# Moving the low-part subtraction of the retention state from VectorE to GpSimd, and the query's to the end of the tile before

### What is the reference?

```python
def step(r, qkv):
    qc, kc, vc = qkv
    qf, kf, vf = qc.astype(F32), kc.astype(F32), vc.astype(F32)
    s = jnp.einsum('bihd,bjhd->bhij', qf, kf) * intra[None]
    o = jnp.einsum('bhij,bjhe->bihe', s, vf)
    o = o + jnp.einsum('bihd,bhde->bihe', qf, r) * q_dec
    r = r * c_dec + jnp.einsum('bjhd,bjhe->bhde', kf * k_dec, vf)
    return r, o.astype(vc.dtype)
...
q, k, v, g = jnp.split(h @ w_in, [RET_QK_W, 2 * RET_QK_W, 2 * RET_QK_W + RET_VW], axis=-1)
...
o, r = retention_scan(q, k, v, r0)
o = head_norm(o, gn_g.reshape(RET_HEADS, RET_DV)).reshape(b, L, RET_VW) * jax.nn.silu(g)
return x + gate[:, None, :] * (o @ w_out), r
```

### What does the change do?

`state_low` moves from VectorE's program to GpSimd's: it is issued there for tile t ahead of the multiply with the gate of the same tile. `query_low` stays on VectorE, but is issued at the end of tile t for tile t + 1, ahead of the last head's second `half_low` and of the split of the weights, instead of behind the strips' update of tile t + 1. The semaphores and their counts are the same.

```diff
@@ gpsimd @@
+            def state_low(h, c):
+
+                pool.wait_ge(hi_made, 14 * h + 2 * c + 1)
+                pool.tensor_tensor(state_lo[:, :, :], state[:, :, :], state_hi[:, :, :].bitcast(F32), ALU.subtract).then_inc(state_split, 1)
+
             for sem_, count in pr.intake_free:
                 pool.wait_ge(sem_, count)
             load_v(0)
@@ gpsimd @@
                     if t < PT and PT * h + t + 1 < RH * PT:
                         load_v(PT * h + t + 1)
+                    if t + 1 < PT:
+                        state_low(h, t)
                     pool.wait_ge(g_evac, n + 1)
                     pool.wait_ge(o_scaled, n + 1)
                     pool.tensor_tensor(o_t, o_t, g_t[:, :], ALU.mult).then_inc(gated, 1)
@@ vector @@
-            def state_low(h, c):
-
-                dve.wait_ge(hi_made, 14 * h + 2 * c + 1)
-                dve.tensor_tensor(state_lo[:, :, :], state[:, :, :], state_hi[:, :, :].bitcast(F32), ALU.subtract).then_inc(state_split, 1)
-
@@ vector @@
                     if t == 1:
                         decay(h, SELF)
-                    if 0 < t < PT:
-                        query_low(h, t)
-                        state_low(h, t - 1)
                     if h == RH - 1:
                         half_low(t, 0)
                     statistics(h, t)
@@ vector @@
                     if t + 1 < PT:
                         decay(h, t + 1)
                     coefficients(n)
+                    if t + 1 < PT:
+                        query_low(h, t + 1)
                     if h == RH - 1:
                         half_low(t, 1)
```

### What did one profiled run look like?

How to read it: one execution, slowest core, us unless ns; L and a number is a source line. 1 busy time by engine, 2 the same in 40 slices (tenths; PEclk the granted TensorE clock), 3 DMA queues, 4 the chain that set the end, 5 groups by cost and what they waited for, 6 DMA issues and landing times.

```text
span 1746.8 us, 22716 instructions
## 1 busy us (share of the span) xinstructions
PE 1676.6 (96%) x8641; PEld 1355.8 (78%) x8641; DVE 805.5 (46%) x1644; ACT 594.9 (34%) x982; POOL 381.8 (22%) x501
## 2 busy tenths in 40 slices
PE   3999999999989999999989999999999999999998
PEld 2899997777866767767668888888788876888987
DVE  4664442212145565556553333665554106655442
ACT  4221121111134545545540223533322116444442
POOL 2111112111123334333222223514210000110000
PEclk7999999999999999999999999999999999999999
DMA  9544545553456766577664312221323726443201
GB/s 303 183 146 172 190 142 199 174 214 132 148 166 202 233 186 221 184 223 224 206 223 131 104 53 72 109 97 62 104 83 101 207 90 189 144 116 103 73 25 37
DMA packets 147438, 260.77 MB, mean 149 GB/s; under 512 B 17124, under 2 KB 70528, under 8 KB 147331
## 3 DMA queue, kind: packets, MB, share of 16 engines
q1 hardware_dynamic: 114546, 167.23, 30.6%
q0 software_dynamic: 32784, 92.08, 15.3%
HBM read 178.83 MB, written 80.43 MB: 148 GB/s over the span
## 4 chain that ended last, share of the span: by engine, by line
PE 83%; DVE 6%; ACT 3%; issue 3%; POOL 1%; DMA 1%; SPq 0%; DVEq 0%; POOLq 0%; ACTq 0%
PE trunk_ps L1112 34%; PE in_ps_o L537 12%; PE in_ps_o L533 11%; PE tail_ps L2047 6%; PE tail_ps L2038 4%; PE tail_ps L2005 3%; PE trunk_ps L1138 2%; PE trunk_ps L1154 2%; PE tail_ps L2015 2%; DVE room L1552 1%; PE tail_ps L1973 1%; PE in_ps_o L558 1%; PE trunk_ps L1148 1%; POOL room L1424 1%; PE trunk_ps L1214 1%
## 5 line engine op out<-in xcount | busy, mean ns | idle before, releaser
L1112 PE MATMUL trunk_ps<-w_hi,hT_hi 128*128 128x512 f32 x1008 | 405.3, 402 | 0.6 <-DVE w_lo L210 0.6
L1112 PE MATMUL trunk_ps<-w_hi,hT_lo 128*128 128x512 f32 x1008 | 400.1, 397 | 0.0
L1112 PE MATMUL trunk_ps<-w_lo,hT_hi 128*128 128x512 f32 x1008 | 398.2, 395 | 0.0
L1112 PEld LDWEIGHTS trunk_ps<-w_hi,hT_hi 128*128 128x128 f32 x1008 | 189.9, 188 | 57.1 <-issue 13.2
L1112 PEld LDWEIGHTS trunk_ps<-w_hi,hT_lo 128*128 128x128 f32 x1008 | 189.8, 188 | 46.1
L1112 PEld LDWEIGHTS trunk_ps<-w_lo,hT_hi 128*128 128x128 f32 x1008 | 190.0, 188 | 45.1 <-issue 0.7
L210 DVE TENSOR_TENSOR w_lo<-w_raw,w_hi 128x1024 fp32r<-128x1024 f32 x76 | 93.7, 1234 | 125.9 <-ACT w_hi L198 120.4
L533 PE MATMUL in_ps_o<-hT_hi,w_hi 128*128 128x384 f32 x384 | 130.6, 340 | 0.4 <-DVE hT_lo L664 0.4
L533 PE MATMUL in_ps_o<-hT_hi,w_lo 128*128 128x384 f32 x384 | 129.1, 336 | 0.0
L533 PE MATMUL in_ps_o<-hT_lo,w_hi 128*128 128x384 f32 x384 | 129.0, 336 | 0.0
L537 PE MATMUL in_ps_o<-w_hi,hT_hi 128*128 128x512 f32 x288 | 114.4, 397 | 0.0
(11 more groups left out here) (262 smaller groups left out, 3042.5 us busy)
## 6 DMA issues: line engine op xcount, KB each, us to landing
w_raw<-in_a_w_in SPq DMA_DIRECT2D x96, 256.0 KB, 3.1
room<-in_state_ret SPq DMA_DIRECT2D x64, 256.0 KB, 4.4
out_state_sample<-room POOLq DMA_DIRECT2D x64, 256.0 KB, 3.3
room<-in_b_ada_w SPq DMA_DIRECT2D x24, 512.0 KB, 6.7
scratch_qkT<-room POOLq DMA_DIRECT2D x48, 192.0 KB, 2.2
scratch_v_hi<-room POOLq DMA_DIRECT2D x36, 256.0 KB, 2.6
scratch_v_lo<-room POOLq DMA_DIRECT2D x36, 256.0 KB, 3.1
room<-scratch_qkT SPq DMA_DIRECT2D x36, 256.0 KB, 4.8
```

What stands on the lines that cost most here:

```text
L1112: ins = pe.matmul(ps[:, bank, :], h[:, k, t * P:(t + 1) * P], w[:, (C0 + j) % 2, k, :], start=k + m == 0, stop=k == KT - 1 and m == 2)
```

### What were the times without the change?

| | |
|---|---|
| time, median of 3 runs | 1746.24 us (1745.23 to 1748.68) |
| profiled execution | time 1748.68 us, span 1746.8 us |
| TensorE matmul busy | 1676.6 us (96%) |
| VectorE busy | 805.5 us (46%) |
| ScalarE busy | 594.9 us (34%) |
| GpSimd busy | 381.8 us (22%) |
| chain that ended last | PE 83%, DVE 6%, ACT 3%, issue 3%, POOL 1%, DMA 1% |

### What happened to the run time?

The kernel now needs 3.2% more time.

The kernel became slower: 1802.66 us (median of 4 runs, 1796.74 to 1810.36) against 1745.81 us before, a ratio of 1.0325 (95% interval 1.0284 to 1.0366). The span of the profiled execution is 1798.5 us, 51.7 us more than before. First the same two views as in the earlier trace rows.

A forecast was written before the change was run, and what follows sets the result against it. The prediction took TensorE to bound the retention stage, so only its waits count. The terms -2 + 2 + 4.5 + 0.8 made about +5 us, giving 1751.2 us, between 1745.0 and 1757.0.

The forecast's parts named there:

- the sign: Whole kernel: slower, by about +5 us; chances slower 0.53, within 0.2% 0.37, faster by over 0.2% 0.10.
- GpSimd's subtraction: Retention stage: the moved subtraction was to take about 2.48 us on GpSimd against 1.22 us on VectorE.
- The 34 us of subtractions that leave VectorE: Retention stage: this work runs beside TensorE, busy about 95% of the time, so only TensorE's waits count.
- The 2.1 us of waits for `state_lo`: Tiles with t = 1: four TensorE waits that the change can take away, -2 us.
- The tiles with t = 3, 5 and 7 of the first three heads: Nine tiles without strips: the subtraction exceeds the 2.55 us slack, late by about 0.2 us each, +2 us.
- the strips were to wait for the second `half_low`: Last head: second `half_low` behind `query_low` holds back the strips; other waits swallow most of it, +0.8 us.
- The gating multiply, Silu and `half_low` of the last head: Last head, t = 1, 3, 5, 7: chain moves some 3.4 us, delaying second half's transposes about 1.8 us; +4.5 us.

### Why the prediction had the sign right and the size wrong

The main cause: VectorE's subtractions with both inputs in SBUF were held by GpSimd's subtraction and gating multiply, which read SBUF at the same time. `query_low`, the subtraction of the query's low part that stayed on VectorE, went from 438 to 2401 ns, 28 times, and the split of the weights from 1305 to 2097 ns. With GpSimd's subtraction replaced by fills in the same place and of about the same length the two took 425 and 1303 ns, and the kernel 1754.7 us instead of 1802.7 us. So 48 of the 57 us hang on the subtraction as against fills, which read nothing; they are another kind of operation too, and no run separates the two. The Trainium skill, "SBUF — State Buffer", section "Who interferes with whom", states the hold as a rule: a DVE instruction with two SBUF inputs contends with a GpSimd instruction that reads SBUF, not with one that only writes it. The traces agree: a subtraction that began 0.25 us into GpSimd's 2.39 us ended 0.28 us after it, one beside the fills took 0.42 us, and `half_low`, with one input in PSUM, took its usual 0.68 us inside GpSimd's multiply.

- GpSimd's subtraction was put at about 2.48 us. That held: 2373 ns. On VectorE it had been 1215 ns. The Trainium skill, "GPSIMD Engine Reference", section 4.1 "Engine selection", puts two-input operations at about twice VectorE's time, and the trace agrees with 1.95.
- The 34 us of subtractions that leave VectorE were said to run beside TensorE, so that only TensorE's waits count. That held, but the price list behind it left all other operations of VectorE at their old length. This is the step that failed. VectorE gave away 34.0 us and its busy time rose by 35 us, since a held instruction counts as busy.
- The trace of the kernel before had the hold in small. Three of its twelve splits of the weights in this stage began inside GpSimd's gating multiply; each took 1.54 us and ended 1.08 us after the multiply, while the other nine took 1.23 us:

```profile
785.39 1.28 POOL L1472 TENSOR_TENSOR room<-room 128x512 f32<-128x512 f32 x1 [1.68 <-ACT room L1359]
786.21 1.54 DVE L210 TENSOR_TENSOR w_lo<-w_raw,w_hi 128x1024 fp32r<-128x1024 f32 x1 [1.78 <-ACT w_hi L198]
```

- The 2.1 us of waits for `state_lo` were to go away, a gain of 2 us. The waits went, but the gain didn't come: those waits lay in the tiles with t = 1, and in the last three heads these tiles took 11.5, 13.2 and 13.2 us instead of 11.3, 11.3 and 11.8 us. In the third head TensorE waited 2.6 us before the state update, until the load of v landed, 8.3 us after its issue instead of 5.6 us; why it landed later stays open.
- The tiles with t = 3, 5 and 7 of the first three heads were to cost 2 us, the subtraction being late by 0.2 us in each. That was too low: such tiles took about 10.19 us instead of 9.72 us, so nine of them cost some 4 us. `query_low`, held to the end of GpSimd's subtraction, ended 0.28 us after it and was what TensorE waited for (1.4 us in four waits). With the fills, where `query_low` isn't held, these tiles took 4.1 us longer than with the new order alone; there the length of GpSimd's work is enough.
- The strip tiles (t = 2, 4, 6) of the first three heads had no term at all, and they carry most of the loss, 28.9 us. There `query_low` (+2.0 us) and then the split of the weights (+1.0 us) stand ahead of the strips' update; TensorE's waits for the strips grew from 8.8 to 26.6 us in sum, typical ones from 1.0 to 3.5 us. After such a wait the granted clock was 0.53 to 0.59, near the 1.2 GHz level, for 3.8 us, and the six products of the state update took 2.76 instead of 1.66 us. Such a tile took 17.3 instead of 13.9 us.
- In the last head the strips were to wait for the second `half_low`, now behind `query_low`, for 0.8 us after other waits had swallowed most of it. As long as `query_low` took its 0.4 us this cost nothing that shows: with the new order and `state_low` on VectorE the wait came to 2.3 us at most and the kernel took 1745.9 us, ratio 1.0007 (0.9992 to 1.0022). With `query_low` held it was 4.2 us, and the last head's strip tiles took 9.0 us longer in sum.
- The gating multiply, Silu and `half_low` of the last head were to move back, for 4.5 us of new waits before the second half's transposes. With the fills the chain shows: TensorE waited 1.6 us there at t = 3 and t = 5 (1.8 us had been estimated), and the last head's tiles with t = 1, 3, 5 and 7 took 4.8 us longer than with the new order alone, 1.0 us of it at t = 1, where TensorE waited for the reload of the output rows. In the changed kernel TensorE waited earlier instead at t = 3, 5 and 7, 2.4 to 3.4 us before the first half's transposes, for the `half_low` behind the held `query_low`; the four tiles took 9.1 us longer than before the change.

So the sign rests on a reason that exists but is the smaller part: the length of GpSimd's work alone costs +0.61% (0.38 to 0.84), and the kernel with fills, 1754.7 us, lies near the 1751.2 us that were forecast. The larger part, the hold, was neither a term of the sum nor a rival; that it pointed the same way was luck.

The order of the operations and the engine aren't independent: the new order alone cost nothing that shows (ratio 1.0007), GpSimd's subtraction with the old order cost 36 us (1783.0 us), both together 57 us. In the strip tiles of the old order the split of the weights met the subtraction; the new one put `query_low`, and through it everything behind, on the subtraction's end.

### What carries over to other kernels?

Before moving an elementwise operation from VectorE to GpSimd, list what VectorE will run meanwhile. In the retention stage of this kernel every operation of VectorE with both inputs in SBUF that began inside GpSimd's subtraction or gating multiply ended after it, and all that stood behind it in VectorE's order was late too; operations with an input in PSUM, or beside GpSimd's fills, kept their length. In a profile this shows as one line whose mean time jumps at an unchanged shape (438 to 2401 ns), ending together with an instruction of the other engine: look at mean times of untouched lines before looking at waits. And look for it before the move: where the two engines already meet, a few instances of one line that are longer than the others (1.54 us among 1.23 us) show it.

### What was not expected of the hardware?

Holding goes both ways, and here whoever waited went next: with GpSimd's subtraction in the old order of VectorE, GpSimd's gating multiply, issued right as its own subtraction ended, took 2.24 us instead of 1.28 us and ended 1.13 us after VectorE's waiting split, in nine tiles. And a wait cost TensorE more than its length: in the strip tile shown 3.5 us of idle time were followed by 3.8 us at a granted clock of 0.53 to 0.59, and over the whole execution TensorE was 15.6 us longer busy with the same matmuls.
